# A two-block transformer layer on one core: norms of the dense part tile by tile, wider modulation chunks, more early weight splits

## The chip, the cores and the metric

The kernel runs on one core of one Trainium2 chip. TensorE (PE) multiplies matrices into PSUM banks; VectorE (DVE), ScalarE (ACT) and GpSimd (POOL) work elementwise between SBUF and PSUM (POOL on SBUF alone); SyncE (SP) here issues only DMAs. Every engine takes its own instructions in program order and waits on semaphores. The metric is the time of one execution on the device in microseconds.

## The reference, cut to what matters

Two blocks follow each other on 256 tokens of width 1024, in f32. The first (attention, then a PEER layer that gathers 128 expert rows of `u` and of `v` for each token) is touched only at its end. The second, dense block is

```python
mod = (silu(c) @ w_ada + b_ada).reshape(B, 3, 3, 1024)     # for each of three parts s: shift, scale, gate
u = modulate(rmsnorm(h, norm1_g), mod[:, 0, 0], mod[:, 0, 1])
h = h + 0.5 * mod[:, 0, 2] * swiglu(u, ffn1_w_gu, ffn1_w_down)          # feed-forward width 2816
u = modulate(rmsnorm(h, norm2_g), mod[:, 1, 0], mod[:, 1, 1])
h = h + mod[:, 1, 2] * mixer(u, ...)                        # short convolution + stick-breaking attention
u = modulate(rmsnorm(h, norm3_g), mod[:, 2, 0], mod[:, 2, 1])
h = h + 0.5 * mod[:, 2, 2] * swiglu(u, ffn2_w_gu, ffn2_w_down)
out = rmsnorm(h, final_g)
```

with `modulate(x, shift, scale) = x * (1 + scale) + shift` and `rmsnorm(x, g) = x / sqrt(mean(x*x) + eps) * g`.

## The kernel before

The order of the work is written out by hand, one instruction stream for each engine. Tokens lie in two tiles of 128 (`tt` 0 and 1); `hx` holds the residual rows, 128x1024 for each tile.

**The gather.** 32 groups of 8 slots (16 of each tile). For a group POOL issues 8 row gathers of `u` and, one group later, 8 of `v` (L727), all into the same 8 buffers; a buffer is refilled only once its reader has signalled it (`rows_used`). VectorE multiplies each `u` row with the token and sums (L1787). ACT applies Gelu to the 8 sums (L880); in the next iteration VectorE multiplies the gate in (L1794); ACT then writes one diagonal matrix for each of 6 slots (`diag_group`, L891); PE multiplies these with the `v` rows (`sum_group`, L1257); the other 2 rows of 8 are added by VectorE (`add_row`, L1804). In iteration g, ACT does Gelu and the diagonals of g, VectorE the products of `u` g, the gates and the added rows of g-1.

**Early weight work.** Feed-forward weights come by SP in slots of 1 MB, six in a ring, three for a block of two inner tiles j. ACT rounds a slot to its high part (`w_hi`, L897), VectorE subtracts to get the low part in place (`w_lo`, L1687), and PE multiplies high and low parts in three products. Two slots are split during iterations 24 to 26 of the gather.

**A norm (`norm_rows`, `norm_part`, `transposed_norm`).** VectorE sums squares of both tiles (L1865), ACT takes both roots (L921), VectorE the reciprocals, then scales both tiles into `nrm` (L1877). PE turns 16 pieces of 128x128 (L1032). VectorE and ACT apply scale and shift to four of the eight 128x256 columns each (L1886, L928), both round to `u_hi`, VectorE subtracts once over all 128x2048 to `u_lo` (L1894). PE's next product waits for that last one.

**A feed-forward part (`ffn`, `silu_part`, `ffn_rows`, `each_block`).** PE does `up(j)` (L1302) and `down(j-2)` (L1316) in turn for 22 j; ACT does the silu (L940), VectorE the product, its rounding and its low part (L1908, L1910, L1912). Between the two tiles of a block ACT and VectorE split the next block's slots. At the end VectorE waits for the last `down` of both tiles, and adds the gated result for all four halves.

**Modulation.** POOL computes `silu(c) @ w_ada` for the parts: s = 0 while attention runs, s = 1 and 2 after the last gather. It loads 4x256 columns at a time (512 KB) in two buffers, multiplies with `c_act`, adds pairwise (512, then 256 columns) and adds into a sum that starts as bias (L680). PE adds that over the partitions (`modulation(s)`, L1218 and L1220, three jobs, each in its own bank), ACT copies the results out (`ada_out`), POOL forms the scale (`final_scale`). PE does this for s = 1 after the first feed-forward part, and for s = 2 after the mixer's last matmuls (`wo`, L1450).

Of the kernel before, what the change touches and what calls it, by code (L numbers as in the profile page):

```python
# [18 lines left out]
P = 128  # L19
# [34 lines left out]
ADA_W = 256  # L54
# [44 lines left out]
def program(nc, t, out):  # L99

    ctx = ExitStack()
    with ctx:
# [111 lines left out]
        rows_late = [area(arena, o, D) for o in (*range(0, 7 * D, D), 27680 + 20 * P)]  # L214
# [18 lines left out]
        def on_pe(tt, slot):  # L233
# [11 lines left out]
        late = area(arena, B0 + 3 * D, 4 * D + D)  # L245
        ada_sum = [[area(arena, B0 + 7168, D), area(arena, B0 + 7168 + D, D), gate1]] + 2 * [[late[:, m * D:(m + 1) * D] for m in range(3)]]
        CHUNK = KD // 2 * ADA_W
        ada_chunk = [[(area(ring, 9984 + i * CHUNK, CHUNK) if s == 0 else late[:, 3 * D + i * CHUNK:3 * D + (i + 1) * CHUNK])
                      .rearrange("p (k n) -> p k n", k=KD // 2) for i in range(2)] for s in range(3)]

# [5 lines left out]
        part = area(arena, 5632, D)  # L256
        g_final = area(arena, 6656, D)
# [86 lines left out]
        gps, gps_go = signal("gps"), sem("gps_go")  # L344
# [3 lines left out]
        mix_hi_ready, mix_lo_ready, conv_in = signal("mix_hi_ready"), signal("mix_lo_ready"), signal("conv_in")  # L348
        u_hi_ready, u_split, h_order = signal("u_hi_ready"), signal("u_split"), signal("h_order")
# [4 lines left out]
        u_even, u_odd = signal("u_even"), signal("u_odd")  # L354
# [4 lines left out]
        ffn_out = signal("ffn_out")  # L359
# [19 lines left out]
        ROUTE_AT = {2: (0, 1), 12: (1, 0), 13: (1, 1)}  # L379
# [105 lines left out]
        def each_block(eng, tile, split):  # L485

            def both(i, parity, last=False):
                b = i * 2 + parity
                tile(b * 2, 2 * parity)
                if not last:  # L490
# [3 lines left out]
                split(i, parity, 2)  # L494
            for parity in range(2):
                both(0, parity)
# [136 lines left out]
        def _(pool):  # L633
# [28 lines left out]
            ADA_OPS = 4  # L662
            CHUNKS = D // ADA_W

            def load_ada(s, m, i, half):

                ks = slice(half * KD // 2, (half + 1) * KD // 2)
                gp.dma_start(ada_chunk[s][half], w_ada[:, ks, bass.ds(i * ADA_W + (3 * s + m) * D, ADA_W)]).then_inc(ld_ada[half], 16)

            def sum_ada(s, m, i, half):  # L670
                pool.wait_ge(ld_ada[half], i * 16 + ((3 * s + m) * CHUNKS * 16 + 16))
                c = ada_chunk[s][half]
                dst = ada_sum[s][m][:, bass.ds(i * ADA_W, ADA_W)]
                ops = [(c, c, spread(c_act[:, half * KD // 2:(half + 1) * KD // 2], P, KD // 2, ADA_W), ALU.mult)]
                ops += [(c[:, 0:w], c[:, 0:w], c[:, w:2 * w], ALU.add) for w in (2, 1)]
                ops += [(dst, dst, c[:, 0], ALU.add)]
                for n, (o, x, y_, op) in enumerate(ops):
                    if n == ADA_OPS - 1:
                        pool.sem_inc(gps_go, 1)
                    gp.tensor_tensor(o, x, y_, op).then_inc(gps.sem, 1)  # L680
                    pool.wait_ge(gps.sem, i * (2 * ADA_OPS) + (gps.sent + half * ADA_OPS + n + 1))

            def modulation(s):
                for half in range(2):
                    load_ada(s, 0, 0, half)
                if s == 2:
                    pool.wait_ge(ada_full.sem, len(ADA_JOBS))
                for m in range(3):
# [1345 lines left out]
```

## Time and profile before

| | us |
|---|---|
| median of 3 runs (lowest, highest) | 1742.33 (1739.77, 1744.32) |
| profiled execution, its own time | 1750.46 |
| span of its instructions | 1748.5 |
| PE / VectorE / POOL / ACT busy | 1300.0 / 1029.3 / 1029.2 / 390.8 |

Times inside the profile count from the span's start. The attention of the first block fills about the first 300 us, the gather runs to 1052, the first feed-forward part from 1069 to 1276, the mixer from 1299 to 1533, and the second feed-forward part from 1542 to about 1734. A line with x2 or more merges like instructions; the bracket at its end is the idle time of that engine just before it and what ended it.

### The profile page before, as it was taken

What the parts mean: (1) busy time and instruction counts of PE and PEld (TensorE: products, weight loads), DVE (VectorE), ACT (ScalarE), POOL (GpSimd) and SP (SyncE); (2) the same over time, 40 slices, a digit from 0 to 9 for tenths busy, and PEclk for the clock granted to TensorE, in tenths of its full rate; (3) what the DMA queues carried; (4) which work ended last, traced back from release to release, by engine and by line L of the source; (5) the groups of instructions that cost most, each with busy time, mean ns of one, the idle gap of its engine ahead of it and who ended that gap; (6) DMA issues with size and microseconds to landing.
All of it is one profiled execution on the core that took longest, in us unless ns stands there. A gap on an engine that the chain in (4) does not pass through costs nothing.

```text
span 1748.5 us, 17930 instructions
## 1 busy us (share of the span) xinstructions
PE 1300.0 (74%) x6189; PEld 927.5 (53%) x6189; DVE 1029.3 (59%) x1761; ACT 390.8 (22%) x663; POOL 1029.2 (59%) x917
## 2 busy tenths in 40 slices
PE   7985699789555535455555576999968888989996
PEld 3434467556222212122222235889868877779995
DVE  3267446885577885455556546666655765354554
ACT  1122322211100220000110013333315250143331
POOL 1588820667776757577777777888868888000000
PEclk9995579889877877677777787999969898989998
DMA  7336302999999979999999993667646555416551
GB/s 267 114 90 222 129 17 97 349 364 374 387 369 371 384 282 395 398 381 381 376 374 347 385 375 111 205 210 255 229 146 215 171 178 183 144 51 215 165 195 61
DMA packets 179706, 435.41 MB, mean 249 GB/s; under 512 B 13881, under 2 KB 84610, under 8 KB 179638
## 3 DMA queue, kind: packets, MB, share of 16 engines
q0 software_dynamic: 84384, 306.26, 46.9%
q1 hardware_dynamic: 94214, 126.18, 21.8%
q10 hardware_dynamic: 1040, 2.10, 0.4%
q8 instruction: 38, 0.62, 0.1%
q14 instruction: 30, 0.25, 0.0%
HBM read 433.44 MB, written 2.14 MB: 249 GB/s over the span
## 4 chain that ended last, share of the span: by engine, by line
PE 50%; DVE 15%; DMA 14%; POOL 10%; issue 7%; ACT 2%; SPq 0%; DVEq 0%; ACTq 0%; POOLq 0%
PE quad L1302 11%; PE quad_a L1257 8%; DMA arena<-in_peer_v_dram,arena 6%; PE quad_a L1316 6%; POOL ring L727 5%; PE quad L1257 5%; PE quad_a L1053 5%; POOL arena L727 5%; PE quad_a L1384 4%; DMA ring<-in_peer_v_dram,arena 3%; DMA ring<-in_ffn_w_gu_dram 2%; PE quad_a L1442 2%; PE quad_a L1450 2%; DMA ring<-in_peer_u_dram,arena 1%; PE quad_a L1148 1%
## 5 line engine op out<-in xcount | busy, mean ns | idle before, releaser
L1257 PE MATMUL quad_a<-arena 128*128 128x512 f32 x384 | 202.4, 691 | 156.5 <-DMA arena<-in_peer_v_dram,arena 156.5
L1257 PE MATMUL quad<-ring,arena 128*128 128x512 f32 x360 | 189.0, 689 | 129.3 <-DMA ring<-in_peer_v_dram,arena 129.3
L1257 PEld LDWEIGHTS quad_a<-arena 128*128 128x128 f32 x384 | 84.5, 225 | 274.4 <-issue 274.0
L727 POOL DMA_INDIRECT ring<-in_peer_u_dram,arena x136 | 141.5, 1040 | 145.1 <-DVE arena L1768 71.7
L680 POOL TENSOR_TENSOR arena<-arena 128x512 f32<-128x512 f32 x144 | 204.7, 1421 | 18.7 <-POOL arena L680 11.0
L1687 DVE TENSOR_TENSOR w_lo<-ring,w_hi 128x2048 fp32r<-128x2048 f32 x66 | 168.5, 2563 | 73.9 <-ACT w_hi L897 73.9
L1302 PE MATMUL quad<-u_hi,w_hi 128*128 128x256 f32 x704 | 201.1, 286 | 11.6 <-DVE u_lo L1894 5.5
L1257 PEld LDWEIGHTS quad<-ring,arena 128*128 128x128 f32 x360 | 79.1, 225 | 235.9 <-issue 235.8
L1302 PE MATMUL quad<-u_lo,w_hi 128*128 128x256 f32 x704 | 200.7, 285 | 0.0
L1302 PE MATMUL quad<-u_hi,w_lo 128*128 128x256 f32 x704 | 200.5, 285 | 0.0
L1787 DVE CUSTOM_DVE_ANT_0 arena<-ring,quad 128x1024 f32<-128x1024 f32 x128 | 155.4, 1221 | 32.2 <-DMA ring<-in_peer_u_dram,arena 27.5
L727 POOL DMA_INDIRECT arena<-in_peer_u_dram,arena x120 | 133.5, 1113 | 62.6 <-PE quad_a L1257 38.1
L1787 DVE CUSTOM_DVE_ANT_0 arena<-arena,quad_a 128x1024 f32<-128x1024 f32 x120 | 145.7, 1221 | 27.1 <-DMA arena<-in_peer_u_dram,arena 19.3
L727 POOL DMA_INDIRECT arena<-in_peer_v_dram,arena x136 | 129.9, 955 | 45.4 <-issue 38.1
L897 ACT ACTIVATE w_hi<-ring 128x2048 fp32r<-128x2048 f32 x66 | 125.9, 1914 | 113.7 <-DMA ring<-in_ffn_w_gu_dram 67.2
L891 ACT ACTIVATE arena<-ident,arena 128x128 f32<-128x128 f32 x192 | 59.6, 389 | 405.0 <-DVE arena L1794 405.0
L1302 PEld LDWEIGHTS quad<-u_hi,w_hi 128*128 128x128 f32 x704 | 136.5, 194 | 14.4 <-issue 11.1
L727 POOL DMA_INDIRECT ring<-in_peer_v_dram,arena x120 | 114.0, 950 | 39.6 <-issue 35.9
L1302 PEld LDWEIGHTS quad<-u_lo,w_hi 128*128 128x128 f32 x704 | 136.3, 194 | 1.6
L1302 PEld LDWEIGHTS quad<-u_hi,w_lo 128*128 128x128 f32 x704 | 136.1, 193 | 0.0
L1804 DVE SCALAR_TENSOR_TENSOR hx<-arena,hx 128x1024 f32<-128x1024 f32 x34 | 43.7, 1285 | 146.3 <-DMA arena<-in_peer_v_dram,arena 146.3
L680 POOL TENSOR_TENSOR arena<-arena,c_act 128x1024 f32<-128x1024 f32 x48 | 107.4, 2238 | 7.0 <-DMA arena<-in_b_ada_dram 3.2
(304 smaller groups left out, 2421.1 us busy)
## 6 DMA issues: line engine op xcount, KB each, us to landing
ring<-in_ffn_w_gu_dram SPq DMA_DIRECT2D x44, 1024.0 KB, 9.2
arena<-in_w_ada_dram POOLq DMA_DIRECT2D x48, 512.0 KB, 4.5
ring<-in_ffn_w_down_dram SPq DMA_DIRECT2D x22, 1024.0 KB, 5.1
ring<-in_w_mix_in_dram SPq DMA_DIRECT2D x20, 1024.0 KB, 5.7
ring<-in_w_ada_dram POOLq DMA_DIRECT2D x24, 512.0 KB, 4.0
arena<-in_peer_w_query_dram SPq DMA_DIRECT2D x4, 2048.0 KB, 8.3
arena<-in_w_in_dram SPq DMA_DIRECT2D x3, 2048.0 KB, 10.1
arena<-in_w_out_dram SPq DMA_DIRECT2D x2, 2048.0 KB, 12.8
```

The lines of the kernel that those rows point to most:

```text
L680: gp.tensor_tensor(o, x, y_, op).then_inc(gps.sem, 1)
L727: gp.indirect_dma_start(out=rows_of(n), out_offset=None, in_=t["peer_" + kind][0], in_offset=bass.IndirectOffsetOnAxis(ap=expert[tt][:, sl ...
L891: diag_ready.mark(ac.activation(diag[:, i % DIAGS], ident, ACT.Copy, scale=gate[tt][:, slot:slot + 1]))
L897: ac.activation(w_hi[slot], w_slots[slot], ACT.Copy).then_inc(hi_ready.sem, 1)
L1053: last = te.matmul(bank[0:ROWS[tt], 0:width], nT[:, k, COL0[tt]:COL0[tt] + ROWS[tt]], rhs[:, k], start=(k == 0), stop=(k == KD - 1))
L1257: last = te.matmul(sum_side[tt][:, cols], diag[:, i % DIAGS], rows_of(n)[:, cols], start=(slot == pe_slots[0]), stop=(slot == pe_slots[-1] ...
L1302: last = te.matmul(psum[c][:, w * SEQ:(w + 1) * SEQ], weight[a][:, k, (c % 2) * P:(c % 2 + 1) * P], (u_hi, u_lo)[b][:, k], start=(k == 0 a ...
L1316: last = te.matmul(psum[4 + 2 * tt + n][:, :], (h_hi, h_lo)[a][:, c, tt * P:(tt + 1) * P], weight[b][:, c % 2, n * 512:(n + 1) * 512], sta ...
L1384: last = te.matmul(bank[:, a * SEQ:(a + 1) * SEQ], w[i][:, k, cols], u[j][:, k], start=start, stop=stop)
L1687: v.tensor_tensor(w_lo[slot], w_slots[slot], w_hi[slot].bitcast(F32), ALU.subtract).then_inc(lo_ready.sem, 1)
L1787: v.tensor_tensor_reduce(out=prod[:, slot % 2], in0=rows_of(n), in1=hn_side[tt], scale=1.0, scalar=0.0, op0=ALU.mult, op1=ALU.add, accum_o ...
L1804: v.scalar_tensor_tensor(out=hx[:, tt], in0=rows_of(n), scalar=gate[tt][:, slot:slot + 1], in1=hx[:, tt], op0=ALU.mult, op1=ALU.add).then_ ...
```

## The change

- **Norms tile by tile.** `turn_sum`, `turn_root`, `turn_scale`, `flips`, `u_high` and `u_parts` replace the old functions. The rows are no longer scaled: PE multiplies the raw `hx` piece with a diagonal matrix of the reciprocal root (`rdiag`), which turns and scales at once. Scale and shift, rounding and subtraction work on one tile at a time, with a semaphore for every 2 of 8 columns, and PE waits for these chunks (`u_chunk`). Tile 0's first norm goes into iterations 18 to 22 of the gather.
- **Early splits.** Five slots instead of two, one for each iteration (`EARLY`). Routing of tile 1 comes two groups earlier. The late row buffers lie elsewhere.
- **Modulation.** For s = 1 and 2 POOL's chunk is 8x256 columns (1 MB), with a product of 2048 columns, sums of 1024 and 512 and a last one of 256; loops are unrolled, the bias is added at the end. PE's jobs use two banks. PE's `modulation(2)` comes before the `wo` matmuls, and ACT's `ada_out(2)` with it.
- **Ends.** The last two `down` steps go tile 0 first, then tile 1, and VectorE takes tile 0's rows when they are done. The first two mixer weights are split before that.

```diff
-        rows_late = [area(arena, o, D) for o in (*range(0, 7 * D, D), 27680 + 20 * P)]
+        rows_late = [area(arena, o, D) for o in (4096, 5120, 6144, 15872, 16896, 22024, 23048, 24072)]
...
+        ADA_K, ADA_W = (4, 8, 8), 256
...
-        ROUTE_AT = {2: (0, 1), 12: (1, 0), 13: (1, 1)}
+        ROUTE_AT = {2: (0, 1), 10: (1, 0), 11: (1, 1)}
+        EARLY = ((0, 0, 0), (0, 0, 1), (0, 1, 0), (0, 1, 1), (0, 0, 2))
...
+        ADA_BANK = {"columns": 2, 0: 3, 1: 2}
...
+                for n in loads:
...
+                    pool.wait_ge(ld_ada[n % 2], 16 * (n // 2 + 1))
+                    c, w = ada_chunk[s][n % 2], ADA_K[s] // 2
+                    dst = ada_sum[s][m][:, i * ADA_W:(i + 1) * ADA_W]
+                    gps.step(pool, gp.tensor_tensor(c, c, spread(c_act[:, q * ADA_K[s]:(q + 1) * ADA_K[s]], P, ADA_K[s], ADA_W), ALU.mult))
+                    while w > 1:
+                        gps.step(pool, gp.tensor_tensor(c[:, 0:w], c[:, 0:w], c[:, w:2 * w], ALU.add))
+                        w //= 2
...
             for kind, group in SETS:
...
+                if (kind, group) == ("v", GROUPS):
+                    final_scale(0)
...
+            def turn_root(s, tt):
+                sc_e.wait_ge(b_sums.sem, QT * s + tt + 1)
+                col = slice(2 * s + tt, 2 * s + tt + 1)
+                b_roots.mark(ac.activation(rstd[:, col], stats[:, col], ACT.Sqrt, bias=eps, scale=1.0 / D))
+
+            def u_high(s, tt):
+                sc_e.wait_ge(mod_ready.sem, s + 1)
+                turn, cols = QT * s + tt, slice(tt * P, (tt + 1) * P)
+
+                def high(j, ready):
+                    sc_e.wait_ge(ready.sem, 2 * turn + j % 2 + 1)
+                    chunk = slice(2 * j, 2 * j + 2)
+                    u_hi_ready.mark(ac.activation(u_hi[:, chunk, cols], uT[:, chunk, cols], ACT.Copy))
+
+                for j in range(2):
+                    high(j, u_front)
+                sc_e.wait_ge(flipped.sem, 2 * turn + 2)
+                for k in range(4, 8):
+                    last = ac.activation(uT[:, k, cols], psum[2 * tt + 1][:, (k - 4) * P:(k - 3) * P], ACT.Identity,
+                                         scale=mod[:, s, 1, k:k + 1], bias=mod[:, s, 0, k:k + 1])
+                    if k % 2:
+                        u_back.mark(last)
+                for j in range(2, 4):
+                    high(j, u_back)
+
             for group in range(QT * GROUPS):
                 gelu_group(group)
...
-                if group == 24:
-                    for c in range(2):
-                        round_slot(0)(0, 0, c)
+                if group == GROUPS + 3:
+                    turn_root(0, 0)
+                if group == GROUPS + 5:
+                    u_high(0, 0)
+                if 24 <= group < 29:
+                    round_slot(0)(*EARLY[group - 24])
                 diag_group(group)
...
             ada_out(1)
-            norm_part(1)
+            for tt in range(QT):
+                turn_root(1, tt)
+            for tt in range(QT):
+                u_high(1, tt)
...
+            def flips(s, tt):
+                pe.wait_ge(n_ready.sem, QT * s + tt + 1)
+                for k in range(KD):
+                    last = te.matmul(psum[2 * tt + k // 4][:, k % 4 * P:(k % 4 + 1) * P], hx[:, tt, k * P:(k + 1) * P], rdiag[tt],
+                                     start=True, stop=True, skip_group_check=True)
+                    if k % 4 == 3:
+                        flipped.mark(last)
...
                 sum_group(group)
+                if group == GROUPS + 4:
+                    flips(0, 0)
...
-                down(20, 0, 5)
-                down(21, 1, 5, final=True)
+                for tt in range(QT):
+                    down(20, 0, 5, tiles=(tt,))
+                    down(21, 1, 5, final=True, tiles=(tt,))
+                if f == 0:
+                    modulation(1)
...
+            pe.wait_ge(z_free.sem, len(z_jobs))
+            modulation(2)
             pe.wait_ge(merged_ready.sem, 4)
...
+            def turn_scale(s, tt):
+                ve.wait_ge(b_roots.sem, QT * s + tt + 1)
+                col = rstd[:, 2 * s + tt:2 * s + tt + 1]
+                step(v.reciprocal(col, col))
+                if s < 3:
+                    n_ready.mark(v.tensor_scalar(rdiag[tt], ident, col, None, ALU.mult))
+                    return
...
+            def u_parts(s, tt):
+                turn, cols = QT * s + tt, slice(tt * P, (tt + 1) * P)
+                ve.wait_ge(mod_ready.sem, s + 1)
+                ve.wait_ge(flipped.sem, 2 * turn + 1)
+                for k in range(4):
+                    last = v.tensor_scalar(uT[:, k, cols], psum[2 * tt][:, k * P:(k + 1) * P], mod[:, s, 1, k:k + 1], mod[:, s, 0, k:k + 1],
+                                           ALU.mult, ALU.add)
+                    if k % 2:
+                        u_front.mark(last)
+                for j in range(4):
+                    ve.wait_ge((u_front if j < 2 else u_back).sem, 2 * turn + j % 2 + 1)
+                    ve.wait_ge(u_hi_ready.sem, 4 * turn + j + 1)
+                    chunk = slice(2 * j, 2 * j + 2)
+                    u_split.mark(v.tensor_tensor(u_lo[:, chunk, cols], uT[:, chunk, cols], u_hi[:, chunk, cols].bitcast(F32), ALU.subtract))
...
                             add_row(tb, slot)
                     if fb == GROUPS - 1:
                         add_sum(tb)
-                if group == 26:
-                    for c in range(2):
-                        lo_early(c)
+                if group == GROUPS + 2:
+                    turn_sum(0, 0)
+                if group == GROUPS + 4:
+                    turn_scale(0, 0)
+                if group == GROUPS + 6:
+                    u_parts(0, 0)
+                if 25 <= group < 30:
+                    lo_slot(0)(*EARLY[group - 25])
...
+                ve.wait_ge(down_tile.sem, 2 * (f + 1))
...
+                for n in range(2):
+                    rows_out(0, n)
+                turn_sum(s, 0)
                 ve.wait_ge(down_done.sem, (f + 1) * FT)
...
+                rows_out(1, 0)
+                turn_scale(s, 0)
+                rows_out(1, 1)
+                turn_sum(s, 1)
+                turn_scale(s, 1)
```

## Rows read from the trace of the kernel before

**Rows 1.** Busy time by stretch (`x` instructions), last columns granted clock, DMA share, GB/s.
```profile
680.00:1052.00 372.00, 215.47 (x408) 89.97 (x408) 196.79 (x293) 37.83 (x115) 259.41 (x253) 0.76 0.98 375
1069.00:1276.00 207.00, 196.11 (x1326) 182.06 (x1326) 126.84 (x98) 69.39 (x55) 171.36 (x114) 0.96 0.66 218
1542.00:1735.00 193.00, 189.90 (x1320) 177.87 (x1319) 95.87 (x99) 67.60 (x54) 0.00 (x0) 0.98 0.46 150
```

**Rows 2.** Timeline of one gather cycle: start us, duration us, engine, line, op, count, [idle before].
```profile
817.73 1.86 ACT L891 ACTIVATE arena<-ident,arena 128x128 f32<-128x128 f32 x6 [12.62 <-DVE arena L1794]
826.55 13.51 PE L1257 MATMUL quad_a<-arena 128*128 128x512 f32 x24 [9.19 <-DMA arena<-in_peer_v_dram,arena]
830.58 1.80 POOL L727 DMA_INDIRECT arena<-in_peer_u_dram,arena  x1 [0.77 <-PE quad_a L1257]
835.39 1.28 DVE L1804 SCALAR_TENSOR_TENSOR hx<-arena,hx 128x1024 f32<-128x1024 f32 x1 [3.82 <-DMA arena<-in_peer_v_dram,arena]
841.60 0.95 POOL L727 DMA_INDIRECT arena<-in_peer_u_dram,arena  x1 [0.30 <-issue]
```

**Rows 3.** Timeline of VectorE in gather iteration 26.
```profile
925.71 4.49 DVE L1687 TENSOR_TENSOR w_lo<-ring,w_hi 128x2048 fp32r<-128x2048 f32 x2
```

**Rows 4.** Timeline between the gather and the first feed-forward part, VectorE and PE.
```profile
1052.34 1.22 DVE L1811 TENSOR_TENSOR hx<-hx,quad_a 128x1024 f32<-128x1024 f32 x1 [0.89 <-PE quad_a L1257]
1059.85 3.65 PE L1032 MATMUL quad<-ident,arena 128*128 128x128 f32 x16 [7.55 <-DVE arena L1877]
1061.05 0.99 DVE L1886 TENSOR_SCALAR arena<-quad,mod 128x256 f32<-128x256 f32 x2 [1.34 <-PE quad L1032]
1069.00 0.55 PE L1302 MATMUL quad<-u_hi,w_hi 128*128 128x256 f32 x1 [5.51 <-DVE u_lo L1894]
```

**Rows 5.** Timeline of POOL, VectorE and PE near the mixer's convolution; last, a line's instructions.
```profile
1447.26 0.83 DVE L1983 TENSOR_SCALAR arena<-arena,gains 128x256 f32<-128x256 f32 x1
1449.16 2.38 DVE L1983 TENSOR_SCALAR arena<-arena,gains 128x256 f32<-128x256 f32 x1
1449.48 1.91 POOL L680 TENSOR_TENSOR arena<-arena,c_act 128x1024 f32<-128x1024 f32 x1
1451.46 2.17 POOL L680 TENSOR_TENSOR arena<-arena 128x512 f32<-128x512 f32 x2
1462.36 7.93 PE L1442 MATMUL quad_a<-arena,ring 128*128 128x256 f32 x24 [8.33 <-DVE arena L1986]
L703 POOL COPY small<-arena x2: 182/183/184, 1270.1 to 1486.3; 128x1 f32<-128x1 f32 x2
```

**Rows 6.** Timeline of PE: three of its pauses in the feed-forward parts.
```profile
1128.36 0.74 PE L1316 MATMUL quad_a<-w_hi,h_hi 128*128 128x512 f32 x2 [3.03 <-DVE w_lo L1687]
1267.38 1.19 PE L1316 MATMUL quad_a<-w_hi,h_hi 128*128 128x512 f32 x2 [3.92 <-DVE w_lo L1687]
1726.52 0.92 PE L1316 MATMUL quad_a<-w_hi,h_hi 128*128 128x512 f32 x2 [1.95 <-DVE w_lo L1687]
```

**Rows 7.** Timeline between the first feed-forward part and the mixer, PE and ScalarE.
```profile
1275.51 3.63 PE L1218 MATMUL quad<-ones,arena 128*128 128x1 f32 x32
1284.11 0.30 ACT L921 ACTIVATE rstd<-stats,eps 128x2 f32<-128x2 f32 x1
1298.88 0.55 PE L1384 MATMUL quad_a<-u_hi,mix_hi_sga 128*128 128x256 f32 x1 [7.89 <-DVE u_lo L1894]
```

**Rows 8.** Timeline of PE and VectorE in the last third (x24: from the chain of waits).
```profile
1494.24 27.89 PE L1450 MATMUL quad_a<-ring,arena 128*128 128x256 f32 x128 [1.51 <-DVE arena L1995]
1521.97 3.65 PE L1218 MATMUL quad<-ones,arena 128*128 128x1 f32 x32
1541.72 0.55 PE L1302 MATMUL quad<-u_hi,w_hi 128*128 128x256 f32 x1 [4.85 <-issue]
1726.52 7.34 PE quad_a L1316 x24
1742.88 2.48 DVE L1874 SCALAR_TENSOR_TENSOR arena<-hx,rstd,arena 128x1024 f32<-128x1024 f32 x2
```

More of the change, by code:

```diff
@@ L483, in mix_hi_of, with each_block, both @@
             return mix_hi[{14: "conv", 15: "sgb"}.get(n, ("conv", "qk")[n % 2])]
-        def each_block(eng, tile, split):
-            def both(i, parity, last=False):
+        def each_block(eng, tile, split, f):
+            def both(i, parity, last=False, early=False):
                 b = i * 2 + parity
                 tile(b * 2, 2 * parity)
-                if not last:
+                if not last and not early:
                     for c in range(2):
@@ L493, in both @@
                 tile(b * 2 + 1, 2 * parity + 1)
-                split(i, parity, 2)
+                if not early:
+                    split(i, parity, 2)
             for parity in range(2):
-                both(0, parity)
+                both(0, parity, early=(f == 0 and parity == 0))
             with eng.Fori(1, 5) as i:
@@ new lines, in load_bias @@
+            def load_bias(s, m, dst):
+                gp.dma_start(dst[0:1], t["b_ada_2"][:, (3 * s + m) * D:(3 * s + m + 1) * D]).then_inc(ld_ada_bias, 16)
+            def modulation(s):
+                loads = [n for n, load in enumerate(ADA_LOADS) if load[0] == s]
+                for n in loads[:2]:
+                    load_ada(n)
+                if s == 0:
+                    for m in range(3):
+                        gps.step(pool, gp.memset(ada_sum[s][m], 0.0))
+                        load_bias(s, m, ada_sum[s][m])
+                    pool.wait_ge(ld_ada_bias, 16 * 3)
@@ L1014, in _ @@
                 round_slot(1)(0, 0, c)
-            ada_out(2)
-            norm_part(2)
+            for tt in range(QT):
+                turn_root(2, tt)
+            for tt in range(QT):
+                u_high(2, tt)
             silu_part(1)
-            norm_part(3)
+            for tt in range(QT):
+                turn_root(3, tt)
         @block.tensor
@@ L1304, in up, with down @@
                     last.then_inc(gu_full.sem, 1)
-                def down(j, c, i, first=False, final=False):
+                def down(j, c, i, first=False, final=False, tiles=range(QT)):
                     pe.wait_ge(h_ready.sem, j + (f * FT + 1))
@@ L1312, in down @@
                     weight = [x.rearrange("p (j n) -> p j n", j=2) for x in (w_hi[slot], w_lo[slot])]
-                    for tt in range(QT):
+                    for tt in tiles:
                         for m, (a, b) in enumerate(THREE):
@@ L1378, in project @@
                     for k in range(KD):
+                        if n == 0 and a == 0 and k % 2 == 0:
+                            u_chunk(1, k // 2)
                         for m, (i, j) in enumerate(THREE):
@@ L1451, in _ @@
                 x_full.mark(last)
-            pe.wait_ge(z_free.sem, len(z_jobs))
-            modulation(2)
-            transposed_norm(2)
+            pe.wait_ge(ada_free.sem, 2 * len(ADA_JOBS))
+            for tt in range(QT):
+                flips(2, tt)
             ffn(1)
```

211 lines of the change are left out of this document (81 added, 130 removed).

## The prediction

> **What bounds the kernel now.** I read the page's slices first, to find the stages, and then the busy time by stretch [rows 1]. In the gather's second half DMA is busy for 0.98 of the time at 375 GB/s: there the row loads set the pace, and VectorE (196.8 of 372 us) and ACT have room. In both feed-forward parts PE sets it: 196.1 of 207 and 189.9 of 193 us. The seams between the stages are serial chains in which nearly all engines wait. Next I read the timeline of one gather cycle [rows 2], of the seams [rows 4, 7, 8], and of PE's pauses [rows 6]. The reader is to see three things. A gather buffer is refilled only after its reader: the diagonals are there at 817.7, PE starts on the `v` rows when the first lands (826.6), POOL refills from 830.6 to 841.6. A seam costs 16.7 us after the gather (1052.3 to 1069.0), 23.4 after the first feed-forward part (1275.5 to 1298.9), 19.8 after the mixer (1522.0 to 1541.7). And VectorE is slower where POOL works: about as many instructions took 126.8 us beside POOL and 95.9 without it [rows 1].
>
> **The change part by part.** Plus is time saved, against the profiled execution's 1750.5 us (span 1748.5). That execution ran 8 us above the median of the runs shown, so I carry the sum, not the level, over to 1742.3.
>
> *Tile 0's norm inside the gather: -11 (-14 to -8).* Costed by instructions it would be nothing: VectorE's sum, scaling and subtractions (some 7 us over three cycles) fit into its idle time. But look at the order. ACT's `u_high(0, 0)` stands in iteration 21, ahead of `diag_group(21)`, and its first wait is for VectorE's first scaled columns. VectorE makes these at the very end of iteration 22, behind the added rows of group 21; the last of these starts when the group's last `v` row is there, 835.4 + 1.3 = 836.7 in [rows 2]. So the diagonals, now ready at 817.7, come only after: two scalings (0.5 us for twice the columns [rows 4], so about 0.35 each) 0.7, then ACT's two roundings, four scalings, two roundings at 0.31 (a diagonal, 1.86 / 6) to 0.5 each, some 3.3, then the first diagonal 0.4: about 841. Queued behind ACT's wait are the diagonals, behind them PE's sums, behind these the six buffers that PE frees, behind them POOL, which refills in order and begins with one of these six. PE needs about 2 us for the first slot, so the first refill starts near 843.3 instead of 830.6. Eight refills at 1.25 us end near 853 instead of 842.5: 11 us late. All eight buffers are full meanwhile, so DMA has nothing to load, and at a share of 0.98 nothing is caught up. Low end 8: from the landing of the last row (835.4) to the first refill DMA is simply empty. High end 14: 12.7 at the first refill, and a slower start of PE.
>
> *Early splits one by one: +2 (0 to 2.2).* Now two follow each other, 4.5 us [rows 3]; singly 2.25 us fit into VectorE's idle time in each cycle. ACT's roundings lie between Gelu and diagonals, 12.6 us apart [rows 2]. Routing two groups earlier moves a load from one pair of iterations to another: nothing. `final_scale(0)` moves ahead of some 250 row gathers in POOL's queue with two tiny instructions: POOL issues 16 x 1.25 = 20 us in a cycle of about 22, nothing.
>
> *Seam after the gather: +7 (4 to 10).* New chain from 1052.3: sum added 1.2, squares of one tile 1.3, root, reciprocal and diagonal about 1.0, four products 0.9 (3.65 / 16 each [rows 4]) and a hop 0.2, two scalings 0.7, rounding 0.4, first subtraction 0.5, hops 0.6: 6.8, first product at 1059.1 instead of 1069.0, +9.9. The other chunks follow at 1.3 us or less, about as PE uses them. Against it: POOL drops its memsets here and begins its first product earlier, in the middle of these short subtractions; one such product holds them up by up to 3.8 us (below). I take 3 off.
>
> *POOL's chunks.* Row against row: the scaling of 128x256 took 0.83 us at 1447.3, and 2.38 at 1449.2, when POOL's product of 1.91 us ran beside it; it ended when POOL did [rows 5]. So a VectorE instruction of this kind waits for POOL's whole instruction. Before, a half chunk has 1.91 + 1.41 + 0.72 + 0.72 us of them (2.17 split two to one; the last add taken like the 256 one) in (1270.1 - 1053) / 24 = 9.0 us [rows 5]. A wait at a random moment is the sum of squares over twice the period, 6.7 / 18.1 = 0.37 us; found: 31 us more over about 75 instructions that read SBUF twice or copy it [rows 1], 0.41. After: 3.8 + 2.8 + 1.4 + 0.7 in about 12.7 us (issue once instead of twice, 0.8 and 0.75 saved for each half), 24.8 / 25.4 = 0.97 us, 2.4 times as long. POOL itself ends sooner: 12 x 12.7 + 3 bias adds = 160 instead of 217 us.
>
> The Trainium skill, page "SBUF — State Buffer", section "Who interferes with whom", says that VectorE and GpSimd share one pair of ports under an exclusive lock, held for the whole instruction, while the other blocks fully. The row at 1449.2 agrees. If the two only shared bandwidth, POOL's total work being nearly the same, the two terms "longer waits" below would be 0 and the sum 8.5 us better. That the length of an instruction is what blocks is the rule that speaks against this change.
>
> *Longer waits in the first feed-forward part: -4 (-15 to 0).* Between a weight's landing and the `down` that needs the block's third slot lie five such VectorE instructions, 5 x 0.56 = 2.8 us later in each of about 8 blocks while POOL is busy. PE already pauses there, 3.0 us at 1128 [rows 6]; a pause in one block gives the next its time back, so about half of the blocks pay half. All of them in full: 22, less the slack; none: 0. *Its end: +2 (0 to 2).* POOL is done by then (160 of about 215 us), so the last split runs as in the second part: 1.95 instead of 3.92 [rows 6].
>
> *Seam to the mixer: +1 (-3 to 3.6).* ACT still copies out all three modulation jobs and loads the root table before `turn_root(1, 0)`, so tile 0's root again comes 8.6 us after the last `down` (1284.1 - 1275.5 [rows 7]); what tile 0's earlier end gains is lost in this wait, and queued behind it on VectorE are tile 1's second half and sum. After it: half a row added 1.5, squares 1.3, root to diagonal 1.0, tile 0's scalings and subtractions 4.7, tile 1's first ones 2.6: 19.8 against 23.4, +3.6. POOL begins its next part in the middle; some nine short instructions wait 0.3 or more each.
>
> *Longer waits in the mixer: -4.5 (-10 to 0).* About 13 such instructions stand on the chain to PE's two 8 us pauses; 13 x 0.56 = 7.3 if all met POOL at random; in a row VectorE gets one in after each POOL instruction, which costs less. *Convolution: +6.3 (0 to 6.3).* PE waits 8.33 us for it [rows 5]. POOL's third part is over by then (begun 7 us after the feed-forward part, 160 us long; the convolution begins 172 after), so each of four groups of a scaling and two adds takes the 1.9 us of the first (1447.3 to 1449.2), and with 1.2 for the last product it ends after 8.8 instead of 15.1 (1447.3 to 1462.4).
>
> *Modulation ahead of `wo`: +1.2 (-1 to 3).* The 7.1 us of PE work move, they don't go; they swallow the 1.5 us pause at 1494.2 [rows 8]. New wait: all 128 `wo` products are queued behind POOL's last part, ready at 1486.3 [rows 5] even before. After `wo` the chain (three adds and sums, diagonals, tile 0, tile 1) is 12.6 us: 7.1 - 1.5 + 12.6 = 18.2 against 19.8, less a little. *End: +2.4 (1.5 to 2.8).* Tile 0's half of the last 7.3 us [rows 8] ends 2.8 earlier, and VectorE's serial chain behind it starts by as much, with one more root in it (0.4).
>
> Sum: -11 + 2 + 7 - 4 + 2 + 1 - 4.5 + 6.3 + 1.2 + 2.4 = +2.4 us, so 1742.3 - 2.4 = 1739.9. What this kernel's measurement can tell from no change is about 0.3%, 5.2 us.
>
> **The rivals.** *A, the dense gains come out in full (faster).* The lock's longer hold costs nothing (+8.5), or the gather's stop is shorter, as VectorE would have to find the group's last row early. For it: POOL's total work is no larger, and only a third of its DVE neighbours lie on PE's path. Against: the row at 1449.2. Time: 1739.9 - 8.5 = 1731; with both seams unhindered (2.9 and 2.6) 1726. *B, POOL's long instructions starve VectorE (slower).* Place: w_lo and the h tiles in the first feed-forward part, the softmax chain in the mixer. Price: -15 instead of -4 and -10 instead of -4.5, seams at +4 and -3: 11 + 5.5 + 3 + 4 = 23.5 worse, 1763; half of it, 1751. It decides once VectorE's 9.2 us a block, with seven waits, pass PE's 17 us, that is from a wait of 1.1 us; I reckon with 0.97. *C, it doesn't do what it says:* tile 0's norm leaves the seam but is paid in the gather; this is in my sum, -11 against +7. If the stop at iteration 21 doesn't happen at all, 1729.
>
> **How the numbers follow.** Forecast 0.50 (own range 1733 to 1747: faster 0.12, same 0.34, slower 0.04). A with C's end without a stop 0.28 (1724 to 1733: faster 0.27, same 0.01). B 0.22 (1747 to 1763: slower 0.18, same 0.04). Faster 0.39, same 0.39, slower 0.22. The range 1724 to 1757 leaves out the far end of B and a little of A.
>
> **What would show it.** Right: in one cycle near 835 the diagonals come after the eight `v` rows, POOL idles some 12 us and DMA drops for about 10; the first product some 9 to 10 us after the sum is added; `w_lo` in the first feed-forward part above its present mean while POOL is busy, at 2.3 after; the convolution without POOL; the last scaling of tile 0 before tile 1's sum. Wrong: diagonals of group 21 on time; VectorE's busy time in the first part at or below 127 us; POOL's third part still running at the convolution.

## The result, and the profile after

The changed kernel takes 1783.5 us (median of 8 runs, 1780.1 to 1791.3) against 1741.7 beside it (8 runs, 1733.0 to 1744.3): 1.0248 times as long, 95% interval 1.0226 to 1.027. The forecast was 1739.9, the range 1724 to 1757. So it is slower, and further than rival B's full price (1763).

I read the stages first. The table gives the length of each stage in us, between the starts of the first and last instructions of its PE work (attention: to the first Gelu of the gather). The kernel before was profiled a second time (a run below); its stages differ from the first profile by up to 9 us, so the column "before" shows both, and the change is to their mean. Plus is longer here, for my terms too.

| stage | before | after | change | my terms |
|---|---|---|---|---|
| attention | 322.6, 321.1 | 332.2 | +10.3 | none |
| gather | 729.1, 722.2 | 737.8 | +12.2 | +11 - 2 |
| seam 0 | 17.3, 17.1 | 7.3 | -9.9 | -7 |
| first feed-forward part | 206.3, 197.2 | 219.5 | +17.8 | +4 - 2 |
| seam to the mixer | 23.6, 24.1 | 30.8 | +7.0 | -1 |
| mixer to the end of `wo` | 222.9, 225.1 | 242.9 | +18.9, 7.1 of it moved here | +4.5 - 6.3 |
| seam 2 | 19.9, 19.5 | 12.6 | -7.1 | moved work, -1.2 |
| second feed-forward part | 191.8, 192.0 | 190.7 | -1.2 | 0 |
| end | 15.0, 15.1 | 11.9 | -3.1 | -2.4 |

**The gather** does what the first term says. Timeline of ScalarE, PE and POOL in the changed kernel (start, duration, engine, line, op, count, [idle before]), answering to [rows 2]:

```profile
839.99 0.42 ACT L919 ACTIVATE u_hi<-arena 128x256 fp32r<-128x256 f32 x1 [33.19 <-DVE arena L1745]
842.88 1.86 ACT L898 ACTIVATE arena<-ident,arena 128x128 f32<-128x128 f32 x6
843.33 12.22 PE L1294 MATMUL quad_a<-arena 128*128 128x512 f32 x24 [21.38 <-ACT arena L898]
847.25 0.94 POOL L735 DMA_INDIRECT arena<-in_peer_u_dram,arena  x1 [14.65 <-PE quad_a L1294]
```

ScalarE sits 33 us in its wait for VectorE's columns, the diagonals of group 21 come at 842.9 behind it, PE starts at 843.3 and POOL's refill idles 14.7 us. The busy times of that stretch show the hole in DMA, 0.59 where the gather has 0.98 [rows 1]:

```profile
830.00:860.00 30.00, 12.22 (x24) 5.11 (x24) 11.15 (x20) 6.54 (x21) 10.87 (x13) 0.72 0.59 213
```

From the Gelu of group 21 to the next it is 38.0 us, where the two profiles of before have 21.5 and 20.8. From that Gelu on the gather is some 19 us longer than before, ahead of it some 7 shorter; why it is shorter there isn't shown.

**Seam 0** is as short as reckoned to the first product ([rows 4]: 1069.0), and then pays POOL. Timeline of VectorE, POOL and PE:

```profile
1077.28 7.74 DVE L1753 TENSOR_TENSOR u_lo<-arena,u_hi 128x256 fp32r<-128x256 f32 x3 [0.16 <-ACT u_hi L919]
1077.22 3.60 POOL L694 TENSOR_TENSOR arena<-arena,c_act 128x2048 f32<-128x2048 f32 x1 [3.53 <-DMA arena<-in_w_ada_dram]
1080.90 3.83 POOL L696 TENSOR_TENSOR arena<-arena 128x1024 f32<-128x1024 f32 x2
1081.15 0.58 PE L1329 MATMUL quad<-u_hi,w_hi 128*128 128x256 f32 x1 [2.26 <-DVE u_lo L1753]
1083.66 0.58 PE L1329 MATMUL quad<-u_hi,w_hi 128*128 128x256 f32 x1 [0.85 <-DVE u_lo L1753]
```

Three subtractions, 0.42 us each alone, take 7.74: each gets in when a POOL instruction ends, and PE waits for them.

**The first feed-forward part.** POOL's part 2 ends at 1227.9, two thirds through. Groups of VectorE instructions with their shapes, changed kernel (busy us, mean ns | idle before), first from 1077.3 to 1228, then from 1232 to 1290:

```profile
L1721 DVE TENSOR_TENSOR w_lo<-ring,w_hi 128x2048 fp32r<-128x2048 f32 x18 | 68.6, 3821 | 5.2 <-ACT w_hi L904 5.2
L1943 DVE CAST h_hi<-arena 128x256 fp32r<-128x256 f32 x15 | 29.7, 1977 | 0.5
L1945 DVE TENSOR_TENSOR h_lo<-arena,h_hi 128x256 fp32r<-128x256 f32 x15 | 24.8, 1655 | 0.5
L1941 DVE TENSOR_TENSOR arena<-arena,quad 128x256 f32<-128x256 f32 x15 | 6.2, 413 | 9.3 <-ACT arena L957 9.3
```
```profile
L1721 DVE TENSOR_TENSOR w_lo<-ring,w_hi 128x2048 fp32r<-128x2048 f32 x9 | 20.6, 2291 | 7.6 <-ACT w_hi L904 7.6
L1945 DVE TENSOR_TENSOR h_lo<-arena,h_hi 128x256 fp32r<-128x256 f32 x7 | 3.0, 425 | 0.2
L1943 DVE CAST h_hi<-arena 128x256 fp32r<-128x256 f32 x7 | 2.1, 295 | 0.2
```

L1941 reads PSUM and keeps its 0.41 us; the three that copy, or read SBUF twice, are the slow ones, and only while POOL works: 1.53, 1.23 and 1.68 us more each (`w_lo`, `h_lo`, cast), 1.48 in the mean of these 48. They come one right behind another, and each ends about its own time after a POOL instruction does (the second add ends at 1159.8):

```profile
1154.16 5.68 POOL L696 TENSOR_TENSOR arena<-arena 128x1024 f32<-128x1024 f32 x2
1158.67 1.45 DVE L1945 TENSOR_TENSOR h_lo<-arena,h_hi 128x256 fp32r<-128x256 f32 x1
1159.91 0.79 POOL L702 TENSOR_TENSOR arena<-arena 128x256 f32<-128x256 f32 x1
1160.04 2.81 DVE L1721 TENSOR_TENSOR w_lo<-ring,w_hi 128x2048 fp32r<-128x2048 f32 x1
```

The same stage's busy times against [rows 1] (PE, its weight loads, VectorE, ScalarE, POOL) show VectorE at 171 us instead of 127. In the 120 us from 1112 on, six blocks, it is busy for 114.9 and PE for 105.1: there VectorE sets the pace.

```profile
1077.30:1296.80 219.50, 199.56 (x1319) 184.46 (x1320) 171.28 (x101) 67.10 (x59) 141.79 (x64) 0.94 0.60 199
1112.00:1232.00 120.00, 105.08 (x684) 96.21 (x684) 114.93 (x55) 36.66 (x29) 110.75 (x49) 0.94 0.66 219
```

**The seam to the mixer**, answering to [rows 7]: POOL's next product starts in the middle, and tile 1's sum of squares (1.22 us for tile 0) waits for it. The root of tile 0 comes 9.1 us after the last `down`, as forecast.

```profile
1306.14 0.29 ACT L910 ACTIVATE rstd<-stats,eps 128x1 f32<-128x1 f32 x1
1307.66 4.15 POOL L694 TENSOR_TENSOR arena<-arena,c_act 128x2048 f32<-128x2048 f32 x1 [2.65 <-DMA arena<-in_w_ada_dram]
1308.38 4.51 DVE L1727 CUSTOM_DVE_ANT_0 arena<-hx 128x1024 f32<-128x1024 f32 x1
1327.64 0.55 PE L1416 MATMUL quad_a<-u_hi,mix_hi_sga 128*128 128x256 f32 x1 [8.64 <-DVE u_lo L1753]
```

**The mixer.** Waits of PE from the seam to the second feed-forward part (total, times, longest), and the convolution's group that [rows 5] shows among POOL's instructions:

```profile
PE quad_a L1416 <- DVE w_lo L1927: 21.5, 3, 15.8
PE quad_a L1416 <- DVE u_lo L1753: 12.0, 3, 8.6
PE quad L1432 <- DVE arena L1987: 9.2, 1, 9.2
```
```profile
L2035 DVE SCALAR_TENSOR_TENSOR arena<-arena,gains 128x256 f32<-128x256 f32 x8 | 3.9, 485 | 0.3
```

The convolution is free of POOL (0.485 us an instruction, 0.812 in both profiles of before; the scaling that took 0.83 in [rows 5] takes 0.35) and its pause of 8.3 us is gone, 2 us more than forecast. But the pause behind the softmax chain, 8.4 us in the first profile of before and 10.7 in the second, is 15.8. Three VectorE instructions of that chain before, and the same three now with POOL beside them:

```profile
1343.60 1.92 DVE L1932 TENSOR_TENSOR arena<-arena 128x1536 f32<-128x1536 f32 x1
1353.53 2.82 DVE L1943 TENSOR_TENSOR arena<-arena 128x1536 f32<-128x1536 f32 x1
1356.38 2.23 DVE L1937 TENSOR_TENSOR arena<-arena,seen 128x512 f32<-128x512 f32 x2
```
```profile
1382.44 4.70 DVE L1982 TENSOR_TENSOR arena<-arena 128x1536 f32<-128x1536 f32 x1
1393.16 5.16 DVE L1993 TENSOR_TENSOR arena<-arena 128x1536 f32<-128x1536 f32 x1
1396.78 5.40 POOL L696 TENSOR_TENSOR arena<-arena 128x1024 f32<-128x1024 f32 x2
1398.35 4.38 DVE L1987 TENSOR_TENSOR arena<-arena,seen 128x512 f32<-128x512 f32 x2
```

**The end** is [rows 8] with tile 0's half ahead of tile 1's, 3.1 us shorter:

```profile
1776.90 1.28 DVE L1738 SCALAR_TENSOR_TENSOR arena<-hx,rstd,arena 128x1024 f32<-128x1024 f32 x1
1781.41 1.29 DVE L1738 SCALAR_TENSOR_TENSOR arena<-hx,rstd,arena 128x1024 f32<-128x1024 f32 x1
```

### The profile page after: what moved, and what is told of

Its sections match the earlier page's. It is cut to its first block, busy times and chain, and to the rows that moved or that the text cites. A ratio compares the mean times of both kernels' runs of the same rounds, so it can differ in the third digit from the quotient of the medians.

```text
span 1785.7 us, 17318 instructions
## 1 busy us (share of the span) xinstructions
PE 1307.9 (73%) x6237; PEld 936.4 (52%) x6237; DVE 1098.4 (62%) x1790; ACT 401.7 (22%) x699; POOL 958.9 (54%) x797
## 4 chain that ended last, share of the span: by engine, by line
PE 48%; DVE 16%; DMA 15%; POOL 11%; issue 7%; ACT 3%; SPq 0%; DVEq 0%; ACTq 0%; POOLq 0%
PE quad L1329 11%; PE quad_a L1294 8%; DMA arena<-in_peer_v_dram,arena 6%; POOL ring L735 6%; PE quad_a L1343 5%; POOL arena L735 5%; PE quad_a L1079 5%; PE quad L1294 4%; PE quad_a L1416 4%; DMA ring<-in_peer_v_dram,arena 3%; DMA ring<-in_ffn_w_gu_dram 2%; DVE w_lo L1721 2%; PE quad_a L1474 2%; PE quad_a L1484 2%; DMA ring<-in_peer_u_dram,arena 1%
## 5 line engine op out<-in xcount | busy, mean ns | idle before, releaser
L1294 PE MATMUL quad<-ring,arena 128*128 128x512 f32 x360 | 184.7, 675 | 127.8 <-DMA ring<-in_peer_v_dram,arena 127.8
L1721 DVE TENSOR_TENSOR w_lo<-ring,w_hi 128x2048 fp32r<-128x2048 f32 x66 | 178.3, 2708 | 56.6 <-ACT w_hi L904 56.4
L1329 PE MATMUL quad<-u_hi,w_hi 128*128 128x256 f32 x704 | 201.8, 287 | 10.3 <-DVE u_lo L1753 6.0
L1849 DVE CUSTOM_DVE_ANT_0 arena<-ring,quad 128x1024 f32<-128x1024 f32 x128 | 155.2, 1221 | 26.6 <-DMA ring<-in_peer_u_dram,arena 19.5
L1329 PEld LDWEIGHTS quad<-u_hi,w_hi 128*128 128x128 f32 x704 | 136.5, 194 | 13.5 <-DVE w_lo L1721 4.7
L696 POOL TENSOR_TENSOR arena<-arena 128x1024 f32<-128x1024 f32 (+1 forms) x48 | 121.3, 2527 | 3.8
L694 POOL TENSOR_TENSOR arena<-arena,c_act 128x2048 f32<-128x2048 f32 x24 | 93.6, 3898 | 6.7 <-DMA arena<-in_w_ada_dram 6.2
```

The costliest lines, as they stand in the source:

```text
L694: gps.step(pool, gp.tensor_tensor(c, c, spread(c_act[:, q * ADA_K[s]:(q + 1) * ADA_K[s]], P, ADA_K[s], ADA_W), ALU.mult))
L696: gps.step(pool, gp.tensor_tensor(c[:, 0:w], c[:, 0:w], c[:, w:2 * w], ALU.add))
L1294: last = te.matmul(sum_side[tt][:, cols], diag[:, i % DIAGS], rows_of(n)[:, cols], start=(slot == pe_slots[0]), stop=(slot == pe_slots[-1] ...
L1329: last = te.matmul(psum[c][:, w * SEQ:(w + 1) * SEQ], weight[a][:, k, (c % 2) * P:(c % 2 + 1) * P], (u_hi, u_lo)[b][:, k], start=(k == 0 a ...
L1721: v.tensor_tensor(w_lo[slot], w_slots[slot], w_hi[slot].bitcast(F32), ALU.subtract).then_inc(lo_ready.sem, 1)
L1849: v.tensor_tensor_reduce(out=prod[:, slot % 2], in0=rows_of(n), in1=hn_side[tt], scale=1.0, scalar=0.0, op0=ALU.mult, op1=ALU.add, accum_o ...
```

## The experiments

Theory L: VectorE waits out whole POOL instructions, and POOL's new form (longer in parts 1 and 2, without the loop's gaps in all three) puts that on PE's path. Rival N: the change's own new VectorE and ScalarE instructions cost the time. The gather's stop is a question by itself. Each run was timed against the kernel before on the same chip in five rounds, the second profile of before excepted. The runs fall into three groups, with 1739.8, 1741.2 and 1741.6 us for the kernel before beside them (up to `old_pool_diag_first`, up to `root_first`, and the rest); a difference between runs of different groups can be wrong by some 2 us for that alone.

**POOL's old form in the changed kernel** (`old_pool`): the functions `load_ada`, `sum_ada` and `modulation` of POOL, and their buffers, as before.

> The changed kernel with one part undone: POOL works the three modulation parts in the old form again (a loop, half chunks of 512 KB, products of 4x256, gaps between instructions), all else as changed. Theory L (VectorE waits out POOL's whole instructions; the new form is longer for parts 1 and 2 and has no gaps in any part): the attention stage gets back 9.5 us (Gelu of group 0 at about 322.6 again), the first feed-forward part 11 of its 13.4, the seam to the mixer 7 and the mixer up to wo 13, of which the convolution takes 8 back (POOL's third part is late again): 1783.5 - 33 = about 1751; the gather's stop at about 831 to 843 stays. Rival N (the slowdown is that of the change's own new VectorE and ACT instructions, single norms and subtractions by chunks; POOL's form hardly matters): 1775 or more, with the first feed-forward part still above 215 us. Rival C (only the gather's stop and nothing else of it matters): within 5 us of 1783.5.

Measured 1753.2 us (1.0091, 1.0065 to 1.0117): 30 of the 42 us are gone, and N falls. Attention is back at 320.1, the first feed-forward part at 192.3, below the kernel before. The seam to the mixer doesn't come back: it is 40.1, because PE now waits there 15.8 us for POOL's part 2.

**POOL's new form alone** (`new_pool_only`), the reverse, in the kernel before.

> The kernel before with one part of the change alone: POOL's modulation in the new form (no loop, 1 MB chunks and products of 8x256 in parts 1 and 2, no gaps). Norms, seams and gather as before. Theory L: the attention stage is 9.5 us longer, the first feed-forward part 11, the mixer's softmax part about 13 and less the convolution's 6 to 8, the seams a few: 1741.7 + 28 = about 1770. Rival N: POOL ends 57 us sooner in each part and nothing else changes: 1735 to 1742.

Measured 1787.4 us (1.0272, 1.0246 to 1.0298): +47.6, more than the whole change costs. Attention 333.4, first feed-forward part 221.4, seam to the mixer 30.7: the lengths of the changed kernel, without any of its norms. L again, with a larger size than I gave it; in the kernel before the form costs more than in the changed one.

**The stop** (`diag_first`):

```diff
-                if group == GROUPS + 5:
+                if group == GROUPS + 6:
                     u_high(0, 0)
```

> The changed kernel with ACT's rounding of tile 0's norm moved by one iteration: it stands in iteration 22, ahead of the diagonals of group 22, instead of in 21, so the diagonals of group 21 no longer wait for VectorE's scaled columns. By the stop theory: the diagonals are about 20 us earlier (near 820 instead of 841), the refill follows the landing of the v rows and not PE's late start, DMA has no hole: 1783.5 - 9 = about 1774. Rival (the 9 us in the gather are spread, by VectorE's added work in its cycles, and the hole is made good): 1780 or more.

Measured 1770.6 us (1.0184, 1.0155 to 1.0212): 12.9 better, 11 by the two ratios. The diagonals now precede the rows, as in [rows 2], and PE waits for the landing instead; DMA is full again (busy times of the same stretch):

```profile
827.52 1.86 ACT L898 ACTIVATE arena<-ident,arena 128x128 f32<-128x128 f32 x6 [13.50 <-DVE arena L1856]
836.61 12.41 PE L1294 MATMUL quad_a<-arena 128*128 128x512 f32 x24 [7.39 <-DMA arena<-in_peer_v_dram,arena]
```
```profile
830.00:860.00 30.00, 14.45 (x27) 6.28 (x28) 20.44 (x36) 4.90 (x15) 21.66 (x23) 0.79 1.00 387
```

**Both** (`old_pool_diag_first`):

> Both at once: POOL's old form and the rounding one iteration later. If the two costs are independent and are all that the change costs, what is left is the gain of the norms tile by tile: seam after the gather 10, after the mixer 8, the end 2.5, against a few us lost elsewhere: 1725 to 1732, under the kernel before (1741.7). If the change has a third cost (longer seam to the mixer, more instructions on VectorE), 1740 or more.

Measured 1736.2 us (0.9977, 0.9952 to 1.0002): a miss of 4 to 11 us. The seams 0 and 2 and the end gain what was said, but the seam to the mixer is 35.0, since PE waits for POOL there:

```profile
1257.27 6.98 PE L1243 MATMUL quad<-ones,arena 128*128 128x1 f32 x32 [10.34 <-POOL small L708]
```

The first feed-forward part now ends 191.5 us after it began, POOL's part 2 only later; what the one gains the wait takes.

**Length or density** (`short_dense`): as `diag_first`, but

```diff
-        ADA_K, ADA_W = (4, 8, 8), 256
+        ADA_K, ADA_W = (4, 4, 4), 256
```

> The changed kernel with the rounding one iteration later (the run diag_first, 1770.6 us, is what it is compared with) and POOL's parts 1 and 2 in half chunks of 512 KB again (products of 4x256), still without a loop and without gaps. It parts the length of POOL's instructions from their density. Theory length: VectorE's wait goes with the length of the POOL instruction it meets; the rounding of h falls from 1442 to about 900 ns, the first feed-forward part from 213.6 to about 203 us, the mixer from 242.8 to 235: about 1752. Theory density: what VectorE gets is the gaps between POOL's instructions, and these stay as few; h's rounding stays above 1300 ns and the time within 5 us of 1770.6.

Measured 1747.1 us (1.0027, 1.0002 to 1.0051): 23.5 us from halving the length of POOL's longest instructions, and with it the size of its loads. VectorE's cast falls by 0.55 us, from 1.40 in `diag_first`:

```profile
L1943 DVE CAST h_hi<-arena 128x256 fp32r<-128x256 f32 x22 | 18.9, 858 | 0.8
```

The mean wait while POOL works, taken as above, falls from 1.33 to 0.61 us, PE's pauses in the part from 18.2 to 6.4, and the part from 213.6 to 196.1. The mixer gains 3.1 (242.8 to 239.7), not the 8 of the theory.

Part 0 was left straight here, with the instruction sizes it had before; attention stays at 333.4. In the five profiles with the straight part 0 attention takes 331.2 to 333.4 us, in the nine with the loop 320.1 to 325.3. So the missing loop has a price of its own, some 10 us. That the gaps are the means is read from POOL (83 to 84 us busy of 100 with the loop, 89 to 90 without), not shown by a run. The first feed-forward part points the same way: with products of 4x256 the mean wait is 0.3 to 0.4 us in the six profiles with the loop there, 0.5 to 0.7 in the three without.

**The early splits** (`two_early`): `old_pool_diag_first` with two splits inside the gather instead of five.

> The run old_pool_diag_first (1736.2 us) with one more part of the change undone: only the first two splits of the first feed-forward part are made inside the gather, as before, not five. If the three more splits are what brought that part from 206.3 to 191.5 us (a lead of some 7 us of VectorE work that is never used up while POOL is busy), it goes back to about 203, of which the seam to the mixer returns up to 10, because PE waits 10.3 us there for POOL anyway: 1736 to 1741. If the lead is worth little, the part stays at 191 to 194 and the time within 3 us.

Measured 1739.0 us (0.9996, 0.9974 to 1.0017): 2.9 longer, which is hardly above what can be told. The part itself is 202.7 instead of 191.5, 6.6 of it in PE's pauses; but this is one profile of each, and the two of the kernel before differ by 9 there. PE waits 1.6 us less for POOL in the seam; where the rest went isn't shown.

**The kernel before, profiled again** (`before_again`):

> The kernel before, unchanged, profiled a second time, to see how far its stages vary from one execution to another. The first profile lay about 8 us above its median. If the first feed-forward part's 206.3 us is typical, it is 204 to 208 again; if that stage was the unlucky one, 195 to 201. The gather and the second feed-forward part should agree within 2 us.

Measured 1735.3 us: the first feed-forward part took 197.2, so the 206.3 of my rows was a long one; the gather differs by 6.9, more than I allowed, the rest by 2.2 or less.

**The seam reordered** (`root_first`): `old_pool_diag_first` with both roots ahead of ScalarE's copies, and tile 0's turn ahead of PE's modulation.

```diff
-            ada_out(1)
             for tt in range(QT):
                 turn_root(1, tt)
+            ada_out(1)
...
                 if f == 0:
+                    flips(1, 0)
                     modulation(1)
```

> The run old_pool_diag_first with the seam to the mixer reordered: ACT takes both roots before it copies out the modulation, and PE turns tile 0 before its modulation products, so that this work lies in the 10.3 us in which PE waits for POOL. By the theory that the seam (35.0 us) is POOL's end plus a serial chain of 24 us, 9 us of that chain go under the wait: about 1727, faster than the kernel before by 0.7%. If the chain behind the modulation (copy, scaling, subtraction) is what ends last anyway, 1733 to 1736.

Measured 1733.0 us (0.9951, 0.9928 to 0.9973): the rival's figure, but not for its reason. From PE's modulation to the mixer's first product it is 16.1 us instead of 24.2, so the chain did get shorter by 8. In this execution POOL's part 2 ended later, and PE's modulation began 17.3 us after the last `down` instead of 10.8: the seam went from 35.0 to 33.4 only.

**Without the products** (`no_products`): `diag_first`, POOL's parts 1 and 2 without products and sums (loads, clearing and the bias adds stay).

> The run diag_first (1770.6 us) without the arithmetic of POOL's parts 1 and 2: their loads, biases and waits stay, their products and sums are left out, so the modulation of these two parts isn't computed. It gives the whole price of POOL's presence from the gather's end on. If POOL's instructions are what slows VectorE there, the first feed-forward part falls from 213.6 to about 190 us (the second part takes 190 to 192 without POOL), the seam to the mixer from 30.8 to about 18, the mixer from 242.8 to 215 or 225: about 1715. If a part of these stages' length has another cause (chunkwise waits, modulation products ahead of wo), it stays: the mixer above 230, the time above 1725.

Measured 1712.6 us (0.9846, 0.9822 to 0.987): POOL's arithmetic after the gather costs the changed kernel 58 us beside the stop. The seam to the mixer is 19.3, which is my chain without POOL (19.8); the mixer is 212.7. The first feed-forward part is 198.3, not the 190 expected: POOL's loads, no longer held up by its products, crowd its beginning (DMA share 1.03 from 1080 to 1100), ScalarE waits 7.2 us for a weight slot, and PE pauses 3.7 us behind it. So 58 us is rather too little.

**Mixed** (`mixed`): `short_dense`, part 0 in the loop, the seam as in `root_first`.

> The run short_dense (1747.05 us) with two things from the other runs: POOL's part 0 in the old loop, with its gaps, and the seam to the mixer reordered as in root_first. Attention 333.4 back to 321, the seam from 25.5 to about 20: 1747 - 12 - 5 = 1730, below root_first (1733.0) and the kernel before (1741.2). If the gain of short_dense against diag_first was bought by POOL's phase against VectorE, not by the length, it scatters: 1735 to 1745.

Measured 1739.6 us (0.9998, 0.998 to 1.0015): a miss, and inside the 1735 to 1745 of the rival, that the gain hangs on how POOL's instructions fall against VectorE's. No run settles that. The profiled execution (1729.4, the lowest of 13) has attention back at 321.2, but the seam at 28.0; why the others are some 10 us longer isn't shown.

**Halves** (`halves`): `mixed`, with each product in two instructions.

```diff
+                    for b in range(2):
+                        part_c, k0 = c[:, 2 * b:2 * b + 2], q * ADA_K[s] + 2 * b
+                        gps.step(pool, gp.tensor_tensor(part_c, part_c, spread(c_act[:, k0:k0 + 2], P, 2, ADA_W), ALU.mult))
```

> The run mixed with POOL's product of 4x256 in parts 1 and 2 split into two instructions of 2x256, the longest POOL instruction there being about half as long. Theory length: VectorE's wait falls again, first feed-forward part from 196 to 193 us, mixer by 3 to 5 us: 1723 to 1728 if mixed takes 1730. If only the step from 8x256 mattered (PE no longer waits in most blocks), within 3 us of mixed.

Measured 1727.5 us (0.9939, 0.9917 to 0.9961): 12 us under `mixed`, and under both kernels. Where the gain lies isn't shown: the profiled executions differ by 0.8 us only (that of `mixed` was its fastest). In them the mixer (229.3 against 234.7) and the seam (24.4 against 28.0) are shorter, as length says, but the first feed-forward part is 200.5 against 195.6, and the mean wait there 0.48 us against 0.51.

**The modulation behind `wo`** (`mod_after_wo`): `mixed` with that order undone.

> The run mixed with one more part of the change undone: the modulation products of the second feed-forward part stand behind wo again, as before. Mixer 7.1 us shorter, seam behind it 7 or more longer (wo to the first product 12.5 now, 19.5 with the modulation in it). By the sum on record the order ahead of wo is worth 1.2 us: no change to be seen, within 3 us. If the modulation behind wo lies beside VectorE's adding of the wo rows and their roots (some 5 us), it is up to 4 us faster than mixed; if the new order is better hidden, 4 us or more slower.

Measured 1737.0 us (0.9978, 0.9959 to 0.9998): 2.6 us from `mixed`, with intervals that overlap. The order is worth nothing that can be told.

## Why the prediction was wrong

*Right.* The stop at iteration 21: the diagonals were forecast at about 841 and came at 842.9, in a cycle that began 1.7 us later than in [rows 2] (Gelu of group 21 at 806.6 against 804.9). The first refill came at 847.3, not at 843.3, since PE took 3.9 us to free its buffer, where 2 were reckoned. The price is 12.9 or, with POOL's old form, 17.0 (1753.2 - 1736.2) against 11. Seam 0, the convolution, tile 0's root 9 us late, the chain of 12.6 us after `wo`, the end. The Trainium skill, page "SBUF — State Buffer", section "Who interferes with whom", has the ports held for the whole instruction; `short_dense` agrees with 23.5 us.

*Wrong, "Longer waits in the first feed-forward part: -4".* The step that failed is the size of the wait. "A wait at a random moment" gave 0.97 us; while POOL works it is 1.48. (The mean over the whole part, 0.99, is near 0.97 by chance: 24 of its 72 instructions lie behind POOL's end and wait for nothing.) VectorE's moments aren't random: its instructions follow one another, and each meets the POOL instruction that began when the last one let go. That is read from rows, not tested by itself. By the prediction's own sum a block then takes VectorE 9.2 + 7 x 1.48 = 19.6 us, more than PE's 17; six blocks in 120 us are 20. So rival B's condition, a wait from 1.1 us, was met, and "a pause in one block gives the next its time back" fails, as VectorE has no time to give. In `short_dense`, with 0.61 us, a block takes it 13.5, and PE's pauses are mostly gone.

The part is 13.2 us longer than in the execution that I read and 17.8 longer than the mean of two, at or beyond my extreme of 15. Of the 17.8, 10.3 are pauses of PE and 7.4 its own busy time, for its clock falls with the pauses: in a stretch in which it was busy 29.5 of 35 us (and VectorE 34.7) the granted clock was 0.85 in the mean, part of the time at 1.2 instead of 2.4 GHz; in the next, busy throughout, 1.00. The prediction had no term for that.

```profile
1155.00:1190.00 35.00, 29.45 (x169) 26.67 (x170) 34.72 (x18) 10.50 (x8) 33.11 (x17) 0.85 0.69 234
1190.00:1215.00 25.00, 24.90 (x175) 23.13 (x174) 23.43 (x11) 8.21 (x7) 24.13 (x10) 1.00 0.63 210
```

*Wrong, "Longer waits in the mixer: -4.5" and "Seam to the mixer: +1".* The mixer lost 11.8 net of the moved 7.1, although the convolution gave back 8.3: the rest lost some 20 (16 in PE's pauses, 4 in its own busy time), more than four times the term. That "in a row VectorE gets one in after each POOL instruction, which costs less" is what the softmax rows refute: 4.70, 5.16 and 4.38 us, where before it was 1.92, 2.82 and 2.23. The seam is the same: 19.3 without products, 30.8 with.

*Missed: POOL's part 0.* Its instructions kept their sizes, so I gave it no term. Without the loop POOL is busy for 89 of 100 us instead of 84, PE's waits for VectorE in attention grow from 36.7 to 43.1 us, and attention takes 10 us longer.

*POOL's sooner end* came (part 2 is over after 151 us, forecast 160), but it pays only in the convolution and in the last third of the first feed-forward part.

Taken off one after the other, POOL's form is worth 30.3 us (1783.5 - 1753.2), the stop 17.0, and the rest gains 3.6 (1736.2 against 1739.8 of before beside it). That is the measured change again, not a check of it. In the other order the stop gives 12.9 and POOL's form 34.4 (1770.6 - 1736.2), and alone, in the kernel before, the form costs 47.6: its price hangs on what stands around it. What stays open is how the loss splits between the gaps and the lengths in the mixer, why `mixed` missed, and how much of POOL's remaining price there (229.3 in `halves` against 212.7) can be avoided.

## What to carry to other kernels

Where two engines exclude each other by whole instructions, cost a change of one by the length of its instructions, not by its own total. Find where the other engine's instructions follow one another, charge them more than a wait at a random moment (here 1.48 us against 0.97), and compare its time for a block, waits included, with that of the engine that it feeds. Take the mean wait only over the time in which both work. And where an in-order queue is given a new wait, look at what stands behind it: moving one call by one iteration was worth 13 to 17 us.

## What was not expected of the hardware

An add on one partition (1x1024) kept POOL busy for 3.1 us at 1404.6 in the changed kernel and for 2.4 at its shortest, no less than an add of that width over 128 partitions (2.4 as well; one of 1024 and one of 512 took 3.83 at 1080.9). VectorE's sum of squares of one tile reads the same rows twice and is shut out too: 4.51 us beside a product of 4.15, against 1.22.
